# A two-layer decoder step on one core: attention and layer norms restaged, prompt tiles taken from the last to the first

**Profiler page.** How to read it: one execution, slowest core, us unless ns; L and a number is a source line. 1 busy time by engine, 2 the same in 40 slices (tenths; PEclk the granted TensorE clock), 3 DMA queues, 4 the chain that set the end, 5 groups by cost and what they waited for, 6 DMA issues and landing times.

```text
span 2085.9 us, 27099 instructions
## 1 busy us (share of the span) xinstructions
PE 1860.7 (89%) x9985; PEld 1550.3 (74%) x9985; DVE 1293.2 (62%) x2144; ACT 909.3 (44%) x1204; POOL 69.0 (3%) x80
## 2 busy tenths in 40 slices
PE   6999789989999999989997899848999999999960
PEld 5777555789999999977775557837777777777750
DVE  3593666445444544545936674338888888888867
ACT  2012555424122122120125553137777777777751
POOL 1000000000000000000000000010000000000003
PEclk9999999989999999979999999768999999999995
DMA  5340101011222222133401010336999999999983
GB/s 226 113 122 36 46 21 41 26 56 60 83 82 82 82 81 82 41 127 113 122 28 54 21 41 26 162 141 251 370 364 358 370 370 369 363 359 369 368 327 122
DMA packets 70414, 337.55 MB, mean 162 GB/s; under 512 B 15794, under 2 KB 28914, under 8 KB 51186
## 3 DMA queue, kind: packets, MB, share of 16 engines
q1 hardware_dynamic: 61506, 308.35, 39.7%
q0 software_dynamic: 7088, 24.43, 3.4%
q10 hardware_dynamic: 1728, 3.54, 0.4%
HBM read 317.50 MB, written 22.85 MB: 163 GB/s over the span
## 4 chain that ended last, share of the span: by engine, by line
PE 76%; DVE 11%; issue 5%; DMA 3%; ACT 2%; POOL 1%; SPq 0%; DVEq 0%; ACTq 0%; POOLq 0%
PE ps L1641 24%; PE ps L1418 14%; PE ps L1743 13%; PE ps L1764 5%; PE ps L1443 3%; PE ps L1547 3%; PE ps L1594 3%; PE ps L1576 2%; DVE w_middle L1324 2%; PE ps L1478 2%; DMA w<-in_moe_gu 1%; DVE hidden_high L1346 1%; PE ps L1592 1%; PE ps L1559 1%; DVE parena L1141 1%
## 5 line engine op out<-in xcount | busy, mean ns | idle before, releaser
L1418 PE MATMUL ps<-h,w 128*128 128x288 f32 x1024 | 254.7, 412 | 4.2 <-ACT h L644 4.2
L1418 PEld LDWEIGHTS ps<-h,w 128*128 128x128 f32 x1024 | 197.4, 193 | 60.1 <-issue 5.0
L725 ACT ACTIVATE w_high<-w 128x1024 fp32r<-128x1024 f32 x82 | 87.0, 1061 | 261.9 <-PE ps L1641 260.7
L1743 PE MATMUL ps<-mixed_high,hidden_low 128*128 128x512 f32 x576 | 190.1, 401 | 6.4 <-DVE hidden_low L1329 6.4
L1743 PE MATMUL ps<-h_high,hidden_low 128*128 128x512 f32 (+1 forms) x576 | 161.4, 358 | 1.7 <-DVE w_middle L1324 1.7
L1641 PE MATMUL ps<-h_high,w_low 128*128 128x288 f32 x672 | 143.9, 296 | 0.0
L1641 PE MATMUL ps<-h_high,w_high 128*128 128x288 f32 x672 | 143.9, 296 | 0.0
L1641 PE MATMUL ps<-h_low,w_high 128*128 128x288 f32 x672 | 143.9, 296 | 0.0
L844 ACT ACTIVATE mixed_high<-w 128x2048 fp32r<-128x2048 f32 x74 | 137.8, 1909 | 5.6 <-DMA w<-in_moe_gu 1.7
L736 ACT ACTIVATE parena<-ps 128x512 f32<-128x512 f32 (+4 forms) x136 | 69.8, 513 | 147.4 <-PE ps L1576 62.2
L1743 PEld LDWEIGHTS ps<-mixed_high,hidden_low 128*128 128x128 f32 x576 | 109.5, 190 | 32.9 <-issue 6.8
(11 more groups left out here) (335 smaller groups left out, 3765.3 us busy)
## 6 DMA issues: line engine op xcount, KB each, us to landing
w<-in_moe_gu SPq DMA_DIRECT2D x63, 2048.0 KB, 8.7
carena<-in_moe_dn SPq DMA_DIRECT2D x50, 1024.0 KB, 8.0
w<-in_split_w SPq DMA_DIRECT2D x82, 512.0 KB, 3.6
w<-in_w_in SPq DMA_DIRECT2D x8, 2048.0 KB, 11.0
bias<-in_moe_dn SPq DMA_DIRECT2D x13, 1024.0 KB
w<-in_moe_gu_last SPq DMA_DIRECT2D x12, 1024.0 KB, 7.1
parena<-sorted_rows POOLq DMA_DIRECT2D x13, 512.0 KB, 6.3
bias<-in_moe_dn SPq DMA_DIRECT2D x12, 512.0 KB, 9.9
```

The costliest lines, as they stand in the source:

```text
L725: done(nc.scalar.activation(piece_parts[p % 4][0], piece_raw[p % 4], ACT.Copy), w_high)
L1418: last = M(PS[0:rows, b + n, 0:HALF], w, act_[:, cols], start=(i == 0), stop=(i == len(steps) - 1))
L1743: last = M(PS[:, 2 + c % 2, 0:n], x_[:, k, :], w[:, k, :], start=(k == j == 0), stop=(k == KD - 1 and j == 2))
```

**Starting point.**

| what | value |
|---|---|
| time, median of 3 runs | 2092.23 us (2084.96 to 2101.53) |
| the profiled execution: time, span | 2087.43 us, 2085.9 us |
| its mean granted TensorE clock | 0.938 |
| busy: TensorE, weight loads | 1860.7 us (89%), 1550.3 us (74%) |
| busy: VectorE, ScalarE, GpSimd | 1293.2 us (62%), 909.3 us (44%), 69.0 us (3%) |

**Reference program.**

```python
def trunk_layer(h, pos0, past, q_block, wbuf, lw, ffn):
    z = h @ lw['w_in'] + lw['b_in']
    glu_in, q, kv_c, kv_s, kv_w, gate, u_pool = jnp.split(z, IN_SPLITS, axis=-1)
    ...
    o_cmp, sel, sel_ok = nsa_compressed_select(q, qpos, kc_full, lw['cmp_pe'], lw['cmp_w'])
    o_slc, o_swa = nsa_sparse_branches(q, pos0, sel, sel_ok, ks_full, kw_ext, swa_pos0, q_block)
    o_att = (gate[..., 0:1] * o_cmp + gate[..., 1:2] * o_slc + gate[..., 2:3] * o_swa).reshape(B, T, D_ATT)
    ...
    mix = jnp.concatenate([y_conv, o_att, y_pool], axis=-1) @ lw['w_out'] + lw['b_out']
    h = layer_norm(ALPHA * h + mix, lw['ln1_g'], lw['ln1_b'])
    h = layer_norm(ALPHA * h + ffn(h), lw['ln2_g'], lw['ln2_b'])

def layer_norm(x, g, b):
    mu = jnp.mean(xf, -1, keepdims=True)
    var = jnp.mean(jnp.square(xf - mu), -1, keepdims=True)
    return (xf - mu) * lax.rsqrt(var + LN_EPS) * g + b

def masked_softmax(s, ok):
    s = jnp.where(ok, s, NEG)
    m = jnp.max(s, -1, keepdims=True)
    e = jnp.where(ok, jnp.exp(s - m), 0.0)
    return e / jnp.maximum(jnp.sum(e, -1, keepdims=True), TINY)
```

**Change tried.** Query heads are no longer written twice with the other key-value head's rows zeroed (`qz`), but side by side (`qp`): partitions 0 to 63 hold a head of key-value head 0 and 64 to 127 one of head 1. A score product takes 64 rows, and two of them follow each other on the two halves of the rows into two banks. The compressed scores take both heads at once by a block-diagonal matrix of keys (`CBD`). A unit now holds a `half`: two heads of each key-value head. A value product takes 256 columns of one key-value head into 64 partitions of the output, in place of 512 columns into 128. Prompt tiles go from 3 to 0; sample units keep their order. The norms of 8 blocks sum squares over all 576 columns, by the function that the convolution's norm uses already, take the root of 128 x 576 and its reciprocal, and multiply with that; the diagonal matrix and its products go. The hunks left out rename, re-index or drop what these need.

```diff
...
@@ -175,7 +176,7 @@
         win_b = YT[:, 2 * EXT:4 * EXT].rearrange("p (c n) -> p c n", c=2)
-        qz = QA[:, 0:NKV * GRP * SEQ].rearrange("p (g j n) -> p g j n", g=NKV, j=GRP)
+        qp = QA[:, 0:GRP * SEQ].rearrange("p (j n) -> p j n", j=GRP)
         qs = QA[:, NKV * GRP * SEQ:].rearrange("p (a b r) -> p a b r", a=NPAIR, b=2)
@@ -201,9 +202,7 @@
         hsum = PA[:, 8 * TOK:9 * TOK]
-        diag = PA[:, 8 * TOK:8 * TOK + 5 * P].rearrange("p (t n) -> p t n", t=5)
-        dev5, rstd5 = SM[:, 20:25], SM[:, 25:30]
-        token_block = lambda t: slice(t * P, (t + 1) * P) if t < 4 else slice(TOK - P, TOK)
+        std = PA[:, 7 * TOK:8 * TOK]
 
@@ -212,7 +211,7 @@
         ident = CON_[:, 0:P]
-        cbias = CON_[:, CON["cbias"]:CON["cbias"] + 256].rearrange("p (i g n) -> p i g n", i=4, g=NKV)
+        cbias = CON_[:, CON["cbias"]:CON["cbias"] + 256].rearrange("p (i k n) -> p i k n", i=4, n=NBP)
 
...
@@ -358,16 +355,23 @@
         for a_ in range(NPAIR):
-            for g in range(NKV):
-                units += [("prompt", a_, g, w) for w in range(2)]
-                if g == 0:
+            for half in range(GRP // 2):
+                units += [("prompt", NPAIR - 1 - a_, half, w) for w in range(2)]
+                if half == 0:
                     units += [("sample", a_, None, w) for w in range(2)]
         U_L = len(units)
         O_L = U_L // 2
 
+        def head_of(half, k):
+            return k % NKV, 2 * half + k // NKV
+
         def n_scores(u):
             kind, _, _, w = units[u]
             return (GRP if kind == "prompt" else 1) + (w == 0)
+
+        def n_steps(u):
+            kind, _, _, w = units[u]
+            return (GRP // NKV if kind == "prompt" else 1) + (w == 0)
 
@@ -536,7 +540,8 @@
             done(nc.gpsimd.memset(SM[:, :], 0.0))
-            done(nc.gpsimd.memset(QA[:, :], 0.0), qz_zeroed)
+            done(nc.gpsimd.memset(CBD[:, :], 0.0))
+            done(nc.gpsimd.memset(QA[:, NKV * GRP * SEQ:], 0.0), qz_zeroed)
             pool.wait_ge(consts_in, 48)
...
@@ -635,8 +640,7 @@
                 squares(lm, src, KD, sq)
-                wait_z(lv)
-                free_z(nc.scalar.activation(dev5, PS[:, z_pair(lv), 0:5], ACT.Sqrt, bias=eps_mean, scale=1.0 / D ** 2))
+                deviation(lv, std)
 
...
@@ -928,17 +931,12 @@
 
-            def norm(lm, lv, lr, src, g):
+            def norm(lm, lv, src, g):
                 center(lm, src, KD)
                 dve.wait_ge(z_free["act"], freed(lv))
-                done(V.reciprocal(rstd5, dev5))
-                for t in (slice(0, 3), slice(3, 5)):
-                    n = t.stop - t.start
-                    done(V.tensor_tensor(diag[:, t, :], ident.unsqueeze(1).to_broadcast([P, n, P]),
-                                         rstd5[:, t].unsqueeze(2).to_broadcast([P, n, P]), ALU.mult), ln_diag)
-                wait_z(lr)
+                done(V.reciprocal(std, std))
                 for k in range(KD):
-                    done(V.scalar_tensor_tensor(out=flat(src[:, k, :]), in0=flat(src[:, k, :]), scalar=g(k), in1=pair(lr),
+                    done(V.scalar_tensor_tensor(out=src[:, k, :], in0=src[:, k, :], scalar=g(k), in1=std,
                                                 op0=ALU.mult, op1=ALU.mult), ln_scaled)
...
@@ -1006,18 +1004,18 @@
                     wait_z(name)
-                    for g in range(NKV):
-                        rows = slice(HD * g, HD * g + HD)
-                        b = PAR_[rows, l * NPAR + PAR["bin"] + 12 + j:l * NPAR + PAR["bin"] + 13 + j]
-                        for ps, lo, hi in pieces(name, rows):
-                            if hi <= SEQ:
-                                done(V.tensor_scalar(qz[rows, g, j, lo:hi], ps, b, HD ** -0.5, ALU.add, ALU.mult))
-                            else:
+                    b = par("bin", l, 12 + j)
+                    for ps, lo, hi in pieces(name):
+                        if hi <= SEQ:
+                            done(V.tensor_scalar(qp[:, j, lo:hi], ps, b, HD ** -0.5, ALU.add, ALU.mult))
+                        else:
+                            for g in range(NKV):
+                                rows = slice(HD * g, HD * g + HD)
                                 for b2 in range(2):
                                     at = b2 * HD + g * 32 + j * TB
                                     ins = V.tensor_scalar(qs[rows, :, b2, at:at + TB],
-                                                          ps.rearrange("p (a b n) -> p a b n", a=NPAIR, b=2)[:, :, b2, :],
-                                                          b, HD ** -0.5, ALU.add, ALU.mult)
+                                                          ps[rows, :].rearrange("p (a b n) -> p a b n", a=NPAIR, b=2)[:, :, b2, :],
+                                                          b[rows, :], HD ** -0.5, ALU.add, ALU.mult)
                                     (free_z if g == 1 and b2 == 1 else done)(ins)
@@ -1026,6 +1024,9 @@
                     done(V.tensor_copy(SM[0:HD, 40:41], ps[:, NBLK, 0:1]))
+                    if c == 0:
+                        for g in range(NKV):
+                            done(V.tensor_scalar(CBD[HD * g:HD * (g + 1), NBP * g:NBP * (g + 1)], ps[:, 0:NBP, g], SM[0:HD, 40:41], None, ALU.add))
                     done(V.tensor_scalar(cct[0:HD, c, :], ps[:, 0:NBLK, 0], SM[0:HD, 40:41], None, ALU.add))
@@ -1068,7 +1069,8 @@
                         pc3 = pc[:, 0:GRP * NBP].rearrange("p (j n) -> p j n", j=GRP)
-                        done(V.tensor_tensor(pc[:, 0:GRP * NBP], ps[:, 0:GRP * NBP], cbias[:, i, g, :], ALU.add), s_read)
+                        done(V.tensor_tensor(pc3, ps[:, 0:GRP * NBP].rearrange("p (j n) -> p j n", j=GRP),
+                                             cbias[:, i, GRP * g:GRP * (g + 1), :], ALU.add), s_read)
                         done(V.tensor_reduce(mx, pc3, AX.X, ALU.max))
@@ -1085,7 +1087,8 @@
                         n = (i + 1) * P
-                        done(V.tensor_tensor_reduce(out=pr[s][:, j, 0:n], in0=bias[:, g * GRP + j, SEQ - n:SEQ], in1=ps[:, 0:n],
+                        kv, head = head_of(g, j)
+                        done(V.tensor_tensor_reduce(out=pr[s][:, j, 0:n], in0=bias[:, kv * GRP + head, SEQ - n:SEQ], in1=ps[:, 0:n],
                                                     scale=1.0, scalar=FLOOR, op0=ALU.add, op1=ALU.max,
@@ -1113,20 +1116,21 @@
                     done(V.reciprocal(rc[:, 0:n], rs[:, 0:n]))
-                    done(V.tensor_tensor(rc[:, 0:n], rc[:, 0:n], gate, ALU.mult))
+                    by_head = rc[:, 0:n].rearrange("p (j k) -> p j k", k=NKV) if n == GRP else rc[:, 0:n]
+                    done(V.tensor_tensor(by_head, by_head, gate, ALU.mult))
 
                 def sums(u):
                     kind, i, g, w = units[u]
                     s, pc = u % 4, pcmp[u // 2 % 2]
                     dve.wait_ge(p_exp, l * U_L + u + 1)
                     if kind == "prompt":
-                        gates = vg[:, i, 256 + 12 * g:268 + 12 * g].rearrange("p (j w) -> p j w", w=3)
+                        gates = vg[:, i, 256:280].rearrange("p (k j w) -> p j k w", k=NKV, w=3)[:, 2 * g:2 * g + 2]
                         if w == 0:
                             pc3 = pc[:, 0:GRP * NBP].rearrange("p (j n) -> p j n", j=GRP)
                             done(V.tensor_reduce(csum, pc3, AX.X, ALU.add))
-                            factors(csum, gates[:, :, 0], GRP)
+                            factors(csum, gates[:, :, :, 0], GRP)
                             done(V.tensor_tensor(pc3, pc3, rc.unsqueeze(2).to_broadcast([P, GRP, NBP]), ALU.mult))
-                        factors(total(s, 0, GRP), gates[:, :, 1 + w], GRP)
+                        factors(total(s, 0, GRP), gates[:, :, :, 1 + w], GRP)
                     else:
@@ -1153,8 +1157,8 @@
                     if kind == "prompt":
-                        rows = slice(HD * g, HD * g + HD)
-                        done(V.tensor_copy(yt[rows, 2:6, i * P:(i + 1) * P], ps[rows, :].rearrange("p (j n) -> p j n", j=GRP)), o_out)
+                        done(V.tensor_copy(yt[:, 2 + 2 * g:4 + 2 * g, i * P:(i + 1) * P],
+                                           ps[:, 0:2 * P].rearrange("p (j n) -> p j n", j=2)), o_out)
                     else:
...
@@ -1432,26 +1436,10 @@
 
-            def norm(lm, lv, lr):
-                i, before = NORM[lm], ln_before[lm][1]
-                pe.wait_ge(ln_summed, i + 1)
+            def norm(lm, lv):
+                pe.wait_ge(ln_summed, NORM[lm] + 1)
                 product(lm, [(MEAN[:, :], hsum)])
-                b = take(lv)
-                for k in range(KD):
-                    pe.wait_ge(ln_squared, before + k + 1)
-                    for t in range(5):
-                        last = M(PS[:, b, t:t + 1], sq[:, k % 2, token_block(t)], MEAN[:, 0:1], start=(k == t == 0), stop=(k == KD - 1),
-                                 skip_group_check=True)
-                    if k < KD - 1:
```

(75 more changed lines are left out.)

**Forecast.** The prediction took TensorE to bound the kernel where the change acts. Attention, 12 + 4 us a layer, stands twice for 32 us, four norms give 28 us: 2092 - 32 - 28 = 2032 us, range 1998 to 2066.

**Effect.** The kernel now needs 3.2% less time.

The changed kernel takes 2026.75 us (median of 4 runs, 2023.70 to 2027.51); the kernel before takes 2094.23 us beside it. The ratio is 0.9677, with a 95% interval of 0.9637 to 0.9718. The profiled execution took 2023.70 us.

The account below looks back on a forecast made before the run.

Parts of the forecast that it names:

- TensorE bounds attention: Attention of the first layer: TensorE limits the kernel where the change acts, busy 45.36 us of a 50 us stretch, VectorE 35.32.
- The halves share the array for a quarter of the time: Score and value products in attention: overlapping halves save a quarter, 21 us, less switching and waits; 12 us a layer on the path.
- The way to the other side: Attention: halves run one after the other, 96 added value instructions expose weight loads and drains, 38 us a layer; about 2140 us; slower 0.04.
- The order saves 4 us a layer by a shorter end: Attention's prompt tiles: large ones first leave only small tiles behind the last scores, though the pipe fills more slowly; 4 us a layer.
- The norms save 7 us each: Four layer norms: wide variances take 8 us instead of 16, the wide reciprocal about replaces what goes; 7 us each, 28 us.

**Why the total of the prediction came out, and two of its steps did not.**

The changed kernel took 2026.75 us where 2032 us had been forecast (1998 to 2066), a saving of 67.5 us for 60. **The main cause:** two savings of about equal size. One is attention, 32.1 us shorter on the chain over both layers, because value and score products halved in width share the TensorE array (a whole value product took 0.86 us, its halves take 0.58) and because the tile order keeps TensorE's clock higher than the halved products alone leave it (0.91 for 0.65 in the first 40 us). The other is the norms, 27.0 us shorter on their chains; with the old norms alone put back the kernel takes 2056.35 us, 29.6 us more. The forecast had 32 and 28 us. Inside attention, though, two steps were wrong in size and in reason.

1. *TensorE bounds attention.* This held with whole products. With the value products alone made whole again, the kernel takes 2057.43 us, 30.7 us more, of an estimated 44.4 us that TensorE saves there in two layers: most of the work saved was on the path.

2. *The halves share the array for a quarter of the time, worth 12 us a layer by themselves.* They share it better: two score products of 512 columns went from 1.72 to 1.06 us, a value product from 0.86 to 0.58 us. The way to the other side, halves that run one after the other and expose weight loads for 38 us a layer, fell with this. But by themselves, with the old norms and tiles from 0 to 3, they shortened attention by 5.8 and 4.3 us only (182.1 to 176.3, 178.9 to 174.6). The step that failed is the one from TensorE's work to the path: it took the clock as given. In that kernel TensorE has less to do in the small first tiles, its granted clock in the first 40 us of attention is 0.65 where it was 0.91, and so part of what the halves save is given back. It is 17.2 us faster in all, and some 5 us of these come from the feed-forward part (point 5).

3. *The order saves 4 us a layer by a shorter end.* This failed too. In the kernel before, the reversed order alone gives nothing (2091.57 beside 2088.66 us, ratio 1.0016, 0.9990 to 1.0042), and attention in its trace is 6.1 us longer over both layers. In the changed kernel the old order costs 17.7 us (2044.42 us), and 23.6 us of attention in the traces. Most of this is clock, and not the order's waits as such: with the old order kept and 29 products a layer that nobody uses put into TensorE's waits, the kernel takes 2026.95 us, as fast as the changed one, and attention is 17.9 us shorter, although TensorE does an estimated 25 us more a layer at full clock. With halved products and small tiles first, TensorE's clock falls to 1.2 GHz in the waits, and the work that comes next runs on it; large tiles first put the end with the low clock, 0.50, behind most of the work. A low clock at the end of attention has a price behind it: the output projections, untouched by the change, take 4.0 us more in both layers (the clock is 0.96 from 371 to 424 us, where it was 1.00 before). That is not the price of the new order: with the new norms, halved products and the old order they take 3.1 us more, and with filler added to that no more than before. The Trainium skill, in "TensorE: Matmul & The Clock Gate", section "What's actually happening", says that the clock is gated by how busy the engine has recently been; the traces here agree, as the filler in the waits raised the clock of the first two stretches of 40 us from 0.66 and 0.77 to 0.79 and 1.00.

4. *The norms save 7 us each.* This held: 5.0, 6.9, 8.2 and 6.9 us. The variances took 8.47 us in place of 16.19, where 8 had been forecast. That is 1.06 us a channel block for the 1.0 us expected; the 1.25 us of the mean product, which was the row named for it, would have given 10 us. The wide reciprocal took 3.77 us, as in the convolution's norm, and about the place of what it replaced: from the last variance to the first scaling it was 5.1 us before and 6.0 us after.

5. *What was not seen.* The dense feed-forward part became 5.4 us shorter, though no instruction on its path changed. At its end one cast on VectorE took 3.76 us where GpSimd's memset of 5,120 columns (4.38 us) ran beside it; with a memset of 1,024 columns (0.95 us) the cast takes 0.46 us. That is 3.3 us. From the cast's end to the end of the part it was 1.1 us longer too: TensorE had waited (busy 2.44 of 5 us) and then ran 5 us at a clock of 0.66, where it stayed at 1.00 in the changed kernel. The last 1.0 us is spread over the part and has no cause shown. All ten traces agree: the two kernels with the long memset have the long cast, and the part takes 418.7 and 418.5 us in them; it takes 413.0 to 414.3 us in the eight with the short memset, also with the old norms. The memset was not put back by itself. The diff had shown the shorter memset, and it was passed over as work of an idle engine. The Trainium skill, in "SBUF — State Buffer", section "SBUF: two separate sides", says that VectorE and GpSimd share a pair of ports under an exclusive lock; the cast, which ended 0.31 us behind the memset's end (875.16 and 874.85 us), agrees.

Three things stay open. One is how the waits must lie for the clock to fall: in the kernel before TensorE was busy only 28.16 of 40 us early in attention, and the clock there was 0.91. Another is what the halved scores give by themselves, since no run took them alone. The third is how the remaining difference between the two orders under filler, 9.5 us of attention in the profiled runs but 2.5 us in the medians, is made up; the same attention code gave 328.9 us in one trace and 332.2 in another, so part of it may be scatter.

The misses of points 2 and 3 nearly cancelled: 24 + 8 us were forecast for halves and order. Halves alone gave 10.1 us of attention, the order alone nothing, and both together 32.1 us. That the 32 us came out is luck.

**What to carry to other kernels.**

A saving on TensorE can become idle time on TensorE, and in this kernel its clock answered to that: after a change that makes its work shorter, read the granted clock by stretch before counting the saving. Where the clock falls, try the work that leaves TensorE waiting behind the heavy work and not ahead of it. Test such a reading by filler in the waits: if useless work raises the clock and makes the kernel faster, the clock was the cost. And when a change shortens an instruction on an engine off the path, look at what ran beside it on the others.

**What the runs showed of the hardware.**

- Float32 products on the two halves of the array overlap, though each is two instructions: four instructions of 512 columns in 1.06 us for 64 rows on each side, where one such instruction on the whole array takes 0.43 us; four of 256 columns into 64 partitions each in 0.58 us.
- The granted clock moved between 0.50 and 1.00 within attention. With halved products and small tiles first, 29 products without use (32.2 us busy) in the waits of layer 0 made attention there 7.6 us shorter.
- Beside a memset of 5,120 columns on GpSimd a float32 cast on VectorE took 8 times as long (3.76 us for 0.46 us) and ended 0.31 us behind the memset; an addition that also began beside it took its usual 0.75 us.
